# Third attention begun early, its output projection begun ahead, and the result scaled by two engines and sent in four transfers

**Profile.** How to read it: one execution, slowest core, us unless ns; L and a number is a source line. 1 busy time by engine, 2 the same in 40 slices (tenths; PEclk the granted TensorE clock), 3 DMA queues, 4 the chain that set the end, 5 groups by cost and what they waited for, 6 DMA issues and landing times.

```text
span 1474.3 us, 21723 instructions
## 1 busy us (share of the span) xinstructions
PE 1414.6 (96%) x8322; PEld 1178.0 (80%) x8322; DVE 848.4 (58%) x1639; ACT 659.7 (45%) x1069; POOL 837.7 (57%) x670
## 2 busy tenths in 40 slices
PE   5999989999999999999999999999999999999997
PEld 2977889999988887546878888888888955888886
DVE  3798677776666687588675334321136568554522
ACT  3455765555543233684342222322236376545442
POOL 1533417998965443585444455444436620699996
PEclk9999999999999999999999999999999989999999
DMA  9657606776775652010445555533333420365664
GB/s 368 253 181 288 228 24 223 247 264 238 246 249 200 197 177 84 31 44 12 174 172 195 189 188 199 198 106 96 101 93 122 117 77 1 117 194 181 189 194 127
DMA packets 71319, 242.53 MB, mean 164 GB/s; under 512 B 7473, under 2 KB 13105, under 8 KB 70833
## 3 DMA queue, kind: packets, MB, share of 16 engines
q1 hardware_dynamic: 68800, 237.15, 48.0%
q10 hardware_dynamic: 2416, 4.00, 0.9%
HBM read 239.02 MB, written 1.05 MB: 163 GB/s over the span
## 4 chain that ended last, share of the span: by engine, by line
PE 44%; POOL 5%; DVE 4%; DMA 2%; ACT 2%; issue 1%; DVEq 0%; ACTq 0%
PE bank L567 10%; PE bank L568 10%; PE bank L569 10%; POOL w_lo L1906 5%; PE bank L576 4%; PE bank L577 2%; DMA raw<-in_up 1%; PE bank L1038 1%; PE cond_a L1038 1%; ACT w_hi L1375 1%; DVE h_both L2125 1%; PE cond_a L1098 1%; PE bank L1046 1%; PE bank L1058 1%; PE cond_b L1058 1%
## 5 line engine op out<-in xcount | busy, mean ns | idle before, releaser
L1906 POOL TENSOR_TENSOR w_lo<-raw,w_hi 128x512 fp32r<-128x512 f32 (+1 forms) x612 | 777.5, 1299 | 599.7 <-ACT w_hi L1375 589.9
L1375 ACT ACTIVATE w_hi<-raw 128x1024 fp32r<-128x1024 f32 (+3 forms) x301 | 308.8, 1029 | 586.7 <-PE bank L569 409.6
L567 PE MATMUL bank<-h_both,w_hi 128*128 128x512 f32 (+1 forms) x1208 | 414.0, 343 | 6.9 <-DVE h_both L2125 1.7
L569 PE MATMUL bank<-h_both,w_lo 128*128 128x512 f32 (+1 forms) x1208 | 410.4, 340 | 0.0
L568 PE MATMUL bank<-h_both,w_hi 128*128 128x512 f32 (+1 forms) x1208 | 410.3, 340 | 0.0
L567 PEld LDWEIGHTS bank<-h_both,w_hi 128*128 128x128 f32 x1208 | 227.0, 188 | 41.0 <-DVE h_both L2125 5.0
L569 PEld LDWEIGHTS bank<-h_both,w_lo 128*128 128x128 f32 x1208 | 227.0, 188 | 26.6
L568 PEld LDWEIGHTS bank<-h_both,w_hi 128*128 128x128 f32 x1208 | 227.1, 188 | 25.4
L2010 DVE CUSTOM_DVE_ANT_0 ada_junk<-ada_w,cond_a 128x1024 bf16<-128x1024 f32 x128 | 153.5, 1215 | 13.1 <-DVE work L2572 7.4
L1992 DVE TENSOR_TENSOR hidden_both<-work,hidden_both 128x256 fp32r<-128x256 f32 (+1 forms) x66 | 56.6, 858 | 141.4 <-ACT hidden_both L1450 141.4
L567 PE MATMUL bank<-hidden_both,w_hi 128*128 128x256 f32 (+1 forms) x374 | 124.3, 332 | 0.7 <-POOL w_lo L1906 0.7
(11 more groups left out here) (450 smaller groups left out, 2201.1 us busy)
## 6 DMA issues: line engine op xcount, KB each, us to landing
raw<-in_up SPq DMA_DIRECT2D x132, 512.0 KB, 3.5
ada_w<-in_ada SPq DMA_DIRECT2D x128, 512.0 KB, 4.5
raw<-in_down SPq DMA_DIRECT2D x48, 448.0 KB, 3.5
raw<-in_out SPq DMA_DIRECT2D x24, 512.0 KB, 3.7
raw<-in_down SPq DMA_DIRECT2D x24, 512.0 KB, 3.6
raw<-in_in SPq DMA_DIRECT2D x24, 512.0 KB, 3.8
arena<-in_ada SPq DMA_DIRECT2D x16, 512.0 KB, 11.7
raw<-in_uq SPq DMA_DIRECT2D x12, 384.0 KB, 3.1
```

Of the source, the lines that this page charges most:

```text
L567: pe.matmul(out, w_h, x_h, start=first, stop=False)
L569: return pe.matmul(out, w_l, x_h, start=False, stop=last)
L1375: act.activation(part_slot(w_hi, f, u), raw_slot(f, u), ACT.Copy).then_inc(s["rounded"], 1)
L1906: pool.tensor_tensor(part_slot(w_lo, f, u)[:, a:b], raw_slot(f, u)[:, a:b], part_slot(w_hi, f, u)[:, a:b].bitcast(F32), ALU.subtract).then ...
```

**Timings so far.**

| | before |
|---|---|
| median of 3 runs | 1475.01 us (1473.5 to 1480.08) |
| the profiled execution's own time | 1476.13 us |
| its span in the profile | 1474.3 us |
| TensorE matmuls busy | 1414.6 us (96%) |
| TensorE weight loads busy | 1178.0 us (80%) |
| VectorE busy | 848.4 us (58%) |
| GpSimd busy | 837.7 us (57%) |
| ScalarE busy | 659.7 us (45%) |

**Reference program.**

```python
def softmax_attention(q, k, v):                       # 16 heads, queries of 96, values of 64
    s = einsum('bqhd,bkhd->bhqk', q, k) * ((QK_NOPE + QK_ROPE) ** -0.5)
    p = softmax(s, axis=-1)
    return einsum('bhqk,bkhd->bqhd', p, v)

def ret_ssd_project(...):                             # second block
    q, k, v, g, z, xbc, dt_raw = split(h @ w_in)
    xbc = silu(depthwise_conv_centred(xbc, conv_w, conv_b))
    dt = softplus(dt_raw + dt_bias)
    ...

def second_block(...):
    for i in range(2):
        ...                                           # retention with SSD, then latent attention
        h_lat = h_lat + m_lat[2] * (mixed @ w_out)
        h_lat = h_lat + m_lat[5] * swiglu(modulate(rms_norm(h_lat), ...), ...)
    return rms_norm(h_lat, final_norm_w)              # [256 tokens, 1024 features]
```

**Patch.** In the third attention, scores 2 and 3 take banks 5 and 4, the round of the third `out2` unit moves from the end of `uq` into the attention, and the Exp table is loaded after query unit 9. The products of the first three `out2` units are begun before and after the last value product. In the second block the value projection is split in two, with the narrow projection `dt` between the halves, and each Silu of the convolution comes one unit later. In the first block's output projection the ada sums (`carried`) run after other residual tiles. At the end GpSimd scales two of eight tiles by a copy of the inverse deviation, and the result leaves in four transfers.

```diff
     out.append(Phase("in1", 24, KD * P))
+    out.append(Phase("vra", 2, KD * P, 2, 2))
     out.append(Phase("dt", 1, KD * 16))
-    out.append(Phase("vr", 4, KD * P, 2, 2))
+    out.append(Phase("vrb", 2, KD * P, 2, 2))
...
         def score_bank(a):
+            if a in (2, 3):
+                return bank[7 - a]
             return (bank[6], bank[7], bank[0], bank[1])[a % 4]
...
-                for half in range(2):
-                    a, b = half * KD // 2, (half + 1) * KD // 2
-                    sp.wait_ge(s["x_ready"], 2 + half)
-                    sp.dma_start(dram["out"][:, a:b, :], X[:, a:b, L0:L1]).then_inc(s["out_done"], 16)
-                sp.wait_ge(s["out_done"], 32)
+                for n, a in ((0, 2), (1, 4), (None, 0), (2, 6)):
+                    if n is None:
+                        sp.wait_ge(s["pool_scaled"], 4)
+                    else:
+                        sp.wait_ge(s["x_ready"], 2 + n)
+                    sp.dma_start(dram["out"][:, a:a + 2, :], X[:, a:a + 2, L0:L1]).then_inc(s["out_done"], 16)
+                sp.wait_ge(s["out_done"], 64)
...
                 def with_mlstm():
+                    idle(bank[3], 3 * P)
...
+            def out_ahead():
+                f = ph["out2"]
+                def some(u, k0, k1):
+                    w_h, w_l = (part_slot(x, f, u, KD) for x in (w_hi, w_lo))
+                    for k in range(k0, k1):
+                        last = two_halves(bank_of(f.first_taken + u), w_h[:, k], w_l[:, k], h_both[:, :, k, late],
+                                          k == 0, k == KD - 1)
+                    return last
+                def before_values():
+                    pe.wait_ge(s["att_e"], 2 * AH + 2 * LH)
+                    pe.wait_ge(s["split"], 2 * (f.first_unit + 2))
+                    pe.wait_ge(s["att_y"], AH // 2 + 4)
+                    some(1, 0, 4)
+                def after_values():
+                    pe.wait_ge(s["att_y"], AH // 2 + KD - 1)
+                    some(1, 4, KD - 1)
+                    pe.wait_ge(s["att_pt"], 2 * AH + 2 * LH)
+                    some(0, 0, KD - 1)
+                    pe.wait_ge(s["att_y"], AH // 2 + KD)
+                    some(0, KD - 1, KD).then_inc(s["steps"], 1)
+                    some(1, KD - 1, KD).then_inc(s["steps"], 1)
+                    pe.wait_ge(s["split"], 2 * (f.first_unit + BANKS))
+                    some(2, 0, KD).then_inc(s["steps"], 1)
+                return before_values, after_values
...
                 def scores(a):
                     h, t = head_of(a)
-                    if a == 2:
+                    if a == 4:
                         pe.wait_ge(s["taken"], ph["out2"].first_taken)
...
+                before_values()
                 values(heads // 2 - 1)
...
-            token_linear("vr", after=ssd_prepare)
+            ssd_prepare(0)
+            token_linear("vrb")
+            ssd_prepare(1)
...
-            pe.wait_ge(s["att_y"], AH // 2 + LH // 2)
-            linear("out2", L0, L1)
+            out_after()
+            linear("out2", L0, L1, first=BANKS)
             ffn(2, L0, L1)
             feature_sums(L0, L1)
+            for i in range(L0 // P, TT):
+                last = pe.matmul(bank[6][:, i * P:(i + 1) * P], inverse[:, i:i + 1].to_broadcast([P, P]), ident,
+                                 start=True, stop=True)
+            last.then_inc(s["inverse_spread"], 1)
...
+                    if name == "uq" and u + 1 == f.units:
+                        ahead = SLOTS - 1
...
+                    if a == 8:
+                        round_next()
...
-                if u >= 16:
-                    act.wait_ge(s["taken"], ph["in1"].first_taken + u + 1)
-                    act.activation(t1[:, u, :], conv1[:, u % 2, :], ACT.Silu).then_inc(s["conv_act"], 1)
+                if u > 16:
+                    silu_conv(u - 1)
...
+                if u == 9:
+                    act.activation(token_std[:, 2:3], ones[:, 0:1], ACT.Exp)
...
             rms_std(L0, L1)
+            act.wait_ge(s["inverse_spread"], norms[0] + 1)
+            act.activation(std[:, L0:L1], bank[6][:, L0:L1], ACT.Copy).then_inc(s["inverse_copied"], 1)
...
+                pool.wait_ge(s["squared"], 6 * KD + 2)
+                for k in range(2):
+                    x = X[:, k, L0:L1]
+                    pool.tensor_scalar(x, x, S("final_norm_2")[:, k:k + 1], None, ALU.mult).then_inc(s["pool_scaled"], 1)
+                pool.wait_ge(s["inverse_copied"], 1)
+                pool.wait_ge(s["pool_scaled"], 2)
+                for k in range(2):
+                    x = X[:, k, L0:L1]
+                    pool.tensor_tensor(x, x, std[:, L0:L1], ALU.mult).then_inc(s["pool_scaled"], 1)
...
             def final_norm(name):
-                for k in range(KD):
+                for k in range(2, KD):
...
-                    if k % 4 == 3:
+                    if k % 2:
                         last.then_inc(s["x_ready"], 1)
...
+                behind_k = {1: 0, 3: 2, 4: 4} if name == "out0" else {k: k for k in range(KD - 1)}
...
-                    if k < KD - 1:
-                        carried(f, units * k)
+                    if k in behind_k:
+                        carried(f, units * behind_k[k])
```

More of the change, by code:

```diff
@@ L123, in steps_after @@
     def steps_after(self, u):
-        if self.name in ("va_gates", "vma", "vmb", "vr"):
+        if self.name in ("va_gates", "vma", "vmb", "vra", "vrb"):
             u = u // 2 * 2 + 1
@@ L368, in build @@
             "swap_done", "log_ready", "rt_sum", "sd_sum", "rt_s", "rt_e", "rt_p", "rt_o", "rt_y",
-            "gn_mid", "gn_inv", "gn_in", "gn_sum", "gn_spread", "gn_std", "gn_act", "gn_done", "dt_cols", "dt_ready", "dt_log", "gn_gate", "sd_t", "sd_tt", "sd_b", "sd_s",
+            "inverse_copied", "pool_scaled", "gn_inv", "gn_in", "gn_sum", "gn_spread", "gn_std", "gn_act", "gn_done", "dt_cols", "dt_ready", "dt_log", "gn_gate", "sd_t", "sd_tt", "sd_b", "sd_s",
             "sd_arg", "sd_e", "sd_p", "sd_o", "sd_y", "sn_in", "sn_sq", "sn_acc", "sn_sum", "sn_std", "sn_inv", "sn_spread",
@@ L1027, in out_first, with attention @@
                 return with_attention, with_mlstm
-            def attention(m, a0, heads, q, k, v):
+            def out_ahead():
[22 more added lines that the diff above has]
+                return before_values, after_values
+            def attention(m, a0, heads, q, k, v, before_values):
                 count = 2 * heads
@@ L1249, in ssd_prepare @@
                         last.then_inc(s["sd_t"], 1)
-                    pe.wait_ge(s["taken"], ph["vr"].first_taken)
+                    pe.wait_ge(s["taken"], ph["vrb"].first_taken)
                     for i in range(TT):
@@ L1313, in _ @@
             linear("in1", 0, TOK, gate=next_h(), after=spread_last, early=True)
+            token_linear("vra")
             linear("dt", 0, TOK, M=16)
-            token_linear("vr", after=ssd_prepare)
+            ssd_prepare(0)
+            token_linear("vrb")
+            ssd_prepare(1)
             ssd_rest = mixer1()
@@ L1349, in _ @@
             pe.wait_ge(s["rope_out"], 1)
+            out_before, out_after = out_ahead()
             attention(att2, 2 * AH, LH, lambda h: qh[0:LQ, h, :], lambda h: kh[0:LQ, h, :],
-                      lambda h, i: vl[:, i, h * LV:(h + 1) * LV])
-            pe.wait_ge(s["att_y"], AH // 2 + LH // 2)
-            linear("out2", L0, L1)
+                      lambda h, i: vl[:, i, h * LV:(h + 1) * LV], out_before)
+            out_after()
+            linear("out2", L0, L1, first=BANKS)
             ffn(2, L0, L1)
             feature_sums(L0, L1)
+            for i in range(L0 // P, TT):
+                last = pe.matmul(bank[6][:, i * P:(i + 1) * P], inverse[:, i:i + 1].to_broadcast([P, P]), ident,
+                                 start=True, stop=True)
+            last.then_inc(s["inverse_spread"], 1)
         @block.scalar
@@ L1383, in phase @@
                     ahead = SLOTS - 1 if u + 1 == f.units and name[:3] in ("out", "dow") else SLOTS
-                    if name == "vr" and u + 2 >= f.units:
+                    if name == "vrb":
                         ahead = f.units - u
+                    if name == "uq" and u + 1 == f.units:
+                        ahead = SLOTS - 1
                     stop = f.first_unit + u + ahead + 1 if more else min(f.first_unit + u + ahead + 1, f.first_unit + f.units)
@@ L1724, in silu_xbc, with silu_conv @@
                     act.activation(t1[:, u - 6, :], t1[:, u - 6, :], ACT.Silu).then_inc(s["gn_act"], 1)
-                if u >= 16:
-                    act.wait_ge(s["taken"], ph["in1"].first_taken + u + 1)
-                    act.activation(t1[:, u, :], conv1[:, u % 2, :], ACT.Silu).then_inc(s["conv_act"], 1)
+                if u > 16:
+                    silu_conv(u - 1)
+            def silu_conv(u):
+                act.wait_ge(s["taken"], ph["in1"].first_taken + u + 1)
```

(27 more changed lines are left out.)

**After the run.** Faster: a run takes 0.7% less time than it did.

The changed kernel takes 1463.97 us, the median of 6 runs (1462.95 to 1465.99), against 1474.01 us (6 runs, 1469.78 to 1480.08) of the kernel before beside it: the ratio is 0.993, with a 95% interval of 0.9913 to 0.9947, or 7.8 to 12.8 us less. The profiled execution took 1463.91 us, its span is 1462.1 us.

What follows compares the result with a forecast made beforehand. At the third attention TensorE was taken to set the end, its idle time and clock being winnable. The terms 5.0 + 1.3 + 1.2 + 1.0 = 8.5 us, off 1475.0, gave 1466.5 us, range 1462.0 to 1472.0 us.

Steps and rivals of the forecast that it cites:

- The attention's start: Third attention's start: first transpose some 3.9 us earlier, plus 1.1 us counted for transposes and scores behind at held clock; 5.0 us.
- The attention's end: Third attention's end: output projection products begun ahead fill TensorE's waits of 0.7 and 1.0 us; 1.3 of 1.7 us counted.
- The very end: Kernel's last scaling: two of eight tiles leave VectorE for GpSimd, 0.8 us; smaller last transfer, 0.4 us; together 1.2 us.
- The earlier edits: Narrow projection and values order, later Silu, moved residual sums: stages where TensorE hardly waits; 1.0 us allowed.
- The way to a slower kernel: In several stages TensorE lacks rounded weights by some 2.8 us, giving about 1483 us; slower by over 0.5%: chance 0.04.

**Why the prediction was right, and which of its terms were not.**

The forecast was 1466.5 us with a range of 1462.0 to 1472.0 us; measured were 1463.97 us, 10.0 us less than the kernel before. The main cause of the outcome is the start of the third attention: with that start alone put back, 4.4 of the 10.3 us that the ratio to the kernel before gives are lost (0.9960 against 0.9930), more than with any other part put back (3.2 us for the second block's order, 2.4 us for the output projection begun ahead, 1.5 us for the first block's edits). These losses are uncertain by some 3 us each. In the traces the third attention, from the end of the query projection to the output projection, takes 3.1 to 6.1 us less with the new start, the second block's stretch 2.1 us less. Four points in turn.

**The attention's start, forecast 5.0 us: the mechanism holds, its size depends on the execution.** The forecast said that TensorE's two waits (2.0 and 1.6 us) and the half clock behind them are the cost. It counted 3.9 us for an earlier first transpose and 1.1 us for the clock behind it. With scores 2 and 3 in free banks and ScalarE's rounding and table load out of the way, the first wait is gone, the first transpose comes 4.0 us earlier within the run (5.3 us after the first score instead of 9.3), the clock stays at 2.4 GHz, and the transposes and scores behind the gap take 2.2 us less. Both halves are shown apart. With dummy products in the two gaps and no wait removed, the clock stays full and the attention is 3.9 us shorter than in the profiled execution of the kernel before; the new start takes 2.2 us more off, without any half clock on either side. With only the banks changed, TensorE has one gap of 2.4 us, its clock halves for 3.4 us, and the attention is 2.3 us longer than with the whole start. But the profiled execution of the kernel before had half clock for 10.2 us. With the changed kernel's other parts and the old start, an execution had it for 3.4 us only, and the start was worth 3.1 us; its first wait was 1.3 us instead of 2.0, so the shorter half clock need not be chance. In the medians the start is worth 2.8 us alone (0.9 to 4.7) and 4.4 us by its removal, both less than the 5.0 us of the forecast. The forecast read one execution and took its clock for the rule; how often each of the two occurs isn't known.

**The attention's end, forecast 1.3 us: right.** The products of the output projection begun ahead save 1.9 us up to its seventeenth product; 0.2 to 0.9 us are given back before the last feed-forward part. The forecast expected the held weight slots to take back 0.4 us. Without the products ahead the ratio is 0.9946 against 0.9930, 2.4 us more, with an uncertainty as large.

**The very end, forecast 1.2 us: half of it.** The last product of the down projection and the end of the span are 0.6 us closer, in all five traces with the new end against the five with the old. VectorE's scaling is shorter by 0.8 us (3.22 us for eight tiles, 2.44 us for six), as forecast. The other 0.4 us, from a smaller last transfer, did not come. The four transfers of the changed kernel, in the view of the tile `out`:

```profile
L548 SPq DMA_DIRECT2D out<-X x4: 372/383/404, 1456.6 to 1458.8; - x4
...
DMA to landing us min/median/max: 2.3/2.5/2.9
```

The last one is issued at 1458.8 us, 0.6 us after VectorE's last tile (1458.18 us), because GpSimd's transfer is issued just ahead of it on the same queue, and it lands 2.9 us later; before, 512 KB were issued at once and landed in 3.0 us. Half the bytes saved 0.1 us, the queue cost 0.6 us. That alone would leave 0.3 us of the 0.8; another 0.4 us lie behind the last landing: the span ends 0.4 us after it instead of 0.8 us, in each of the same five and five traces. Why is open.

**The earlier edits, forecast 1.0 us for want of a wait: too small, and the reason was wrong.** The forecast said that TensorE hardly waits there. It does: 2.3 us for rounded weights, in two pieces, when the value projection follows the narrow projection. The trace suggests why: the narrow one lasts 5.7 us, and the second unit of the value projection's first pair was rounded from 566.8 to 570.4 us, 1.4 us past the first moment at which TensorE could have begun the pair. With that pair put ahead of the narrow projection the stretch around them (547 to 587 us) is 2.1 us shorter in all five traces that have the new order, and as long as before, within 0.03 us, in the four others that have the old one. The order alone gives it, the later Silu nothing there. By the ratios the order and the Silu put back cost 3.2 us, and the order alone gives 1.2 us, an amount that the scatter does not tell from none. For the first block's edits (ada sums moved, one dummy product) nothing could be shown.

The stages add up: 3.1 to 6.1 us at the attention's start, 1.0 to 1.6 us at its end, 0.6 us at the very end and 2.1 us in the second block, 6.8 to 10.4 us together, against 7.8 to 12.8 us measured. So the forecast's sum came near the result with the attention's end about right, the very end at half its forecast, the earlier edits at twice theirs, and the attention's start at 0.6 to 1.2 times its own. That the sum was only 2.5 us off is in part luck: the errors went both ways.

The way to a slower kernel, TensorE starved of rounded weights by the slots held at the attention's end, the later Silu and the moved sums, did not come about: from 1086 us on the changed kernel has one wait for them, of 0.4 us, and over the whole run its waits for them come to 3.2 us, against 4.6 us before.

The changed kernel has GpSimd read the inverse deviation from a copy that ScalarE makes in 0.38 us. The Trainium skill, page "Trainium Kernel Development and Optimization", section "Key Constraints", says that GpSimd cannot access PSUM, which is why the copy is there; no run here tries it without.

**What to carry to other kernels.**

Gaps on TensorE can cost as much again behind them, because the clock may fall to half: here gaps of 1.3 to 2.4 us were followed by 3.4 or 10.2 us of it, while a single gap of 1.7 us was not. A few dummy products in a gap that can't be closed show how much of the cost is the clock. Where a very short phase stands between large ones in a pipeline of weights, look whether the large units behind it can be ready in its time, and put it elsewhere if not. Read a gain that hangs on the clock from several executions, stage by stage, before putting a number on it.

**What the runs showed of the hardware.**

The clock's answer to the same gaps differs from one execution to another. The kernel before and those with the new start alone, the new banks alone and the dummy products alone run the same instructions up to the third attention. Right behind the same waits for rounded weights in the second block (2.3 us in two pieces) the clock was half for 3.4 us in two of these four executions and stayed full in the other two; the stretch from there to about 640 us took 53.2 us with it and 51.8 us without. In windows, the kernel before:

```profile
586.00:590.00 4.00, 3.09 (x15) 3.00 (x15) 0.87 (x2) 3.76 (x5) 3.43 (x3) 0.62 0.43 131
```

and the kernel with the new banks alone:

```profile
586.00:590.00 4.00, 3.09 (x26) 3.00 (x27) 0.87 (x2) 3.95 (x5) 4.00 (x4) 1.00 0.26 88
```

The old start of the attention was profiled three times without dummy products: half clock lasted 10.2 us, 10.2 us and 3.4 us, at waits of 2.0 and 1.6, 1.6 and 1.6, 1.3 and 1.6 us. The new start was profiled five times and never lost the full clock, with a wait of 1.7 us each time.

The Trainium skill, page "TensorE: Matmul & The Clock Gate", part 1, says that the monitor which sets this clock runs free and does not begin anew with the kernel, so that one kernel meets it in different phases. The traces agree with that, by the half clock that two of four executions of the same instructions had behind the same waits, though no run here sets the phase.

The scatter of the whole time seems to have gone down too: six runs of the changed kernel lie within 3.0 us (1462.95 to 1465.99), the six of the kernel before beside them within 10.3 us (1469.78 to 1480.08). Six runs are few, and that fewer half-clock stretches are the reason is argued, not shown.
